# The first up linear as 64-row matmuls in the two halves of the TensorE array

**Profiler page.** The page is one execution under the profiler, slowest core; times in us unless marked ns, Lnnn a source line. Parts: engine busy times, 40 slices in busy tenths (PEclk is TensorE's granted clock), DMA queues, the critical chain, the costliest instruction groups (busy, mean ns, idle before and its releaser), DMA issues.

```text
span 1344.0 us, 17461 instructions
## 1 busy us (share of the span) xinstructions
PE 1328.5 (99%) x6892; PEld 1105.3 (82%) x6892; DVE 826.2 (61%) x1171; ACT 628.5 (47%) x911; POOL 54.6 (4%) x73
## 2 busy tenths in 40 slices
PE   9999999999999999999999999999999999999998
PEld 7787877888888888889988778788898888888886
DVE  5679875685554443334535544444877866666897
ACT  6646768453333333223424555333734333434764
POOL 0000000000001111111000000000000500000000
PEclk9999999999999999999999999999999999999999
DMA  9834412323357677776232212233604625333764
GB/s 375 312 124 149 147 49 86 136 95 141 141 188 190 176 191 178 197 187 170 90 110 66 76 63 71 71 95 116 197 17 168 263 94 141 110 97 115 220 205 139
DMA packets 55152, 193.46 MB, mean 144 GB/s; under 512 B 6368, under 2 KB 8672, under 8 KB 53664
## 3 DMA queue, kind: packets, MB, share of 16 engines
q1 hardware_dynamic: 46448, 156.04, 34.8%
q0 software_dynamic: 8624, 36.31, 10.8%
HBM read 184.46 MB, written 28.05 MB: 158 GB/s over the span
## 4 chain that ended last, share of the span: by engine, by line
PE 92%; DVE 4%; ACT 2%; issue 1%; DMA 0%; SPq 0%; DVEq 0%; ACTq 0%
PE banks L681 25%; PE banks L685 25%; PE banks L682 25%; PE banks L1438 3%; PE banks L1437 3%; PE banks L1436 3%; PE banks L1002 1%; PE banks L845 1%; PE banks L856 1%; PE banks L985 1%; PE banks L848 1%; PE banks L1257 1%; PE banks L1293 1%; DVE w_lo L2079 1%; PE banks L973 1%
## 5 line engine op out<-in xcount | busy, mean ns | idle before, releaser
L681 PE MATMUL banks<-h_hi,w_hi 128*128 128x512 f32 (+1 forms) x1248 | 469.7, 378 | 1.0 <-DVE w_lo L2079 0.5
L682 PE MATMUL banks<-h_hi,w_lo 128*128 128x512 f32 (+1 forms) x1248 | 465.2, 374 | 0.0
L685 PE MATMUL banks<-h_lo,w_hi 128*128 128x512 f32 (+1 forms) x1248 | 460.4, 375 | 0.8 <-DVE h_lo L2433 0.2
L2079 DVE TENSOR_TENSOR w_lo<-raw_w,w_hi 128x1024 fp32r<-128x1024 f32 (+2 forms) x215 | 252.4, 1180 | 238.5 <-ACT w_hi L1474 238.3
L1474 ACT ACTIVATE w_hi<-raw_w 128x1024 fp32r<-128x1024 f32 (+2 forms) x215 | 214.6, 1003 | 193.2 <-PE banks L685 168.7
L681 PEld LDWEIGHTS banks<-h_hi,w_hi 128*128 128x128 f32 x1248 | 234.8, 188 | 47.7 <-issue 6.1
L682 PEld LDWEIGHTS banks<-h_hi,w_lo 128*128 128x128 f32 x1248 | 235.0, 188 | 40.5
L685 PEld LDWEIGHTS banks<-h_lo,w_hi 128*128 128x128 f32 x1248 | 231.4, 188 | 44.9 <-DVE h_lo L2433 1.7
L681 PE MATMUL banks<-a_hi,w_hi 128*128 128x512 f32 (+1 forms) x198 | 72.5, 366 | 0.0
L682 PE MATMUL banks<-a_hi,w_lo 128*128 128x512 f32 (+1 forms) x198 | 72.3, 365 | 0.0
L685 PE MATMUL banks<-a_lo,w_hi 128*128 128x512 f32 (+1 forms) x198 | 72.3, 365 | 0.0
(11 more groups left out here) (353 smaller groups left out, 1911.6 us busy)
## 6 DMA issues: line engine op xcount, KB each, us to landing
raw_w<-in_w_ffn_up SPq DMA_DIRECT2D x44, 512.0 KB, 4.4
raw_w<-in_w_up SPq DMA_DIRECT2D x44, 512.0 KB, 4.0
down_sums<-in_w_down POOLq DMA_DIRECT2D x40, 512.0 KB, 5.3
raw_w<-down_sums SPq DMA_DIRECT2D x25, 512.0 KB, 4.2
raw_w<-in_ada_rows SPq DMA_DIRECT2D x24, 512.0 KB, 4.1
early<-in_ada_turned SPq DMA_DIRECT2D x8, 1024.0 KB, 17.9
raw_w<-in_w_gates SPq DMA_DIRECT2D x16, 512.0 KB, 3.2
raw_w<-in_w_ffn_down SPq DMA_DIRECT2D x16, 448.0 KB, 4.1
```

Source lines behind the costliest of these rows:

```text
L681: e.matmul(dst, lhs_hi, rhs_hi, start=first, stop=False)
L682: e.matmul(dst, lhs_lo, rhs_hi, start=False, stop=False)
L685: return e.matmul(dst, lhs_hi, rhs_lo, start=False, stop=last)
L2079: e.tensor_tensor(lo[:, 0:n], raw[:, i % RAW, 0:n], hi[:, 0:n].bitcast(F32), ALU.subtract).then_inc(s_lo, 1)
```

**Old kernel.**

| | before |
|---|---|
| median of 3 runs | 1345.18 us (1345.04 to 1346.07) |
| span of the profiled execution | 1344.0 us |
| PE (TensorE matmul) busy | 1328.5 us, 99% of the span, 6892 matmuls |
| PEld (TensorE weight load) busy | 1105.3 us, 82%, 6892 loads |
| VectorE busy | 826.2 us, 61% |
| ScalarE busy | 628.5 us, 47% |
| chain that ended last | PE 92%, VectorE 4%, ScalarE 2% |
| granted TensorE clock | 0.9 or more of full speed in each of 40 slices |

**Computes.**

```python
def _conv_ffn(h, w_up, conv_w, conv_b, w_down):
    gate, up = jnp.split(h @ w_up, 2, axis=-1)
    gate = _dwconv(gate, conv_w, conv_b)
    return (jax.nn.silu(gate) * up) @ w_down

def first_block(...):
    ...
        h2 = _modulate(_rmsnorm(x, norm2_g[l]), mod_l[3], mod_l[4])
        x = x + mod_l[5] * _conv_ffn(h2, ffn_w_up[l], ffn_conv_w[l], ffn_conv_b[l], ffn_w_down[l])
```

**Modification.**

`linears_by_rows` takes the place of `linear` for the 41 blocks of the first up linear from the fourth on. Each of the 24 matmuls of a block becomes two of 64 rows (64 of the 128 input features): one with the low partitions, in one half of the array, one with the high partitions, in the other half. Low and high steps alternate; the high rows of a block come nine chunk steps (`lag`) behind its low rows, so they run beside low rows of the next block, which adds into another bank. The high rows begin on a bank when a semaphore says that its low rows are done, and a block's weight tile is counted as used after its high rows.

```diff
--- before.py
+++ after.py
@@ -547,6 +547,7 @@
         s_y2, s_y2_sq, s_y2_bias, s_y2_root, s_y2_f, s_y2_scaled, s_x_turned, s_x_moved, s_gain_row = (
             semaphore(n) for n in ("y2", "y2_square", "y2_bias", "y2_root", "y2_factor", "y2_scaled", "x_turned", "in_x_moved",
                                    "in_gain_row"))
+        s_low_rows = Count(s_sg_turned, 2)
         s_x3 = Count(s_x2_v, 2 * KC)
         s_y2_copied, s_y2_joined, s_w_apart, s_w_moved = Count(s_zval, 2 * AC), Count(s_gate_raw, 2 * AC), Count(s_zexpw, 2 * AC), Count(s_vmid, 32)
         W_MOVES = 2 * PER_PRODUCT * len(SUMMED) + 2 + PER_PRODUCT
@@ -696,6 +697,33 @@
             def tile_of(t):
                 e.wait_ge(s_lo, t + 1)
                 return kept_at(t)[0]
+
+            def linears_by_rows(t, count, place, src_hi, src_lo, lag=KC + 1):
+
+                def steps(part, n):
+                    i, j = divmod(n, KC)
+                    (hi, lo), b, w = kept_at(t + i)[0], place(i), slice(j * P, (j + 1) * P)
+                    if part is low and j == 0:
+                        tile_of(t + i)
+                        free(b)
+                    elif part is high and j == 0:
+                        e.wait_ge(*s_low_rows.at(i + 1))
+                    for lhs, rhs in ((hi, src_hi), (lo, src_hi), (hi, src_lo)):
+                        done = e.matmul(bank[b][:, :], lhs[part, w], rhs[part, j, :], start=(part is low and j == 0 and lhs is hi and rhs is src_hi),
+                                        stop=(part is high and j == KC - 1 and rhs is src_lo), skip_group_check=True)
+                        if part is high and j == KC - 1 and rhs is src_lo:
+                            done.then_inc(s_used, 1)
+                        elif part is low and j == KC - 1 and rhs is src_lo:
+                            done.then_inc(s_low_rows.sem, 1)
+                        yield
+
+                for n in range(count * KC + lag):
+                    both = ([steps(low, n)] if n < count * KC else []) + ([steps(high, n - lag)] if n >= lag else [])
+                    for _ in zip(*both):
+                        pass
+                    for rest in both:
+                        for _ in rest:
+                            pass
 
             def linear_steps(t, n_tiles, b, src_hi, src_lo, ready=None, need=None):
 
@@ -1134,11 +1162,15 @@
             half_linear(tiles[2], places[2], 0, h_hi, h_lo)
             for t, b in zip(tiles, places):
                 half_linear(t, b, 1, h_hi, h_lo, at=HALF, ready=(h_two.hi.sem, h_two.lo.sem), need=second_ready, done=s_used)
-            for o in range(2 * FC):
-                b = (turn + o) % 6
-                if o >= 3:
-                    linear(W["up"] + o, 1, b, h_hi, h_lo)
-                freed[b] = (s_up_act, o // 2 + 1) if o % 2 else (s_up_conv, o // 2 + 1)
+            def place_of_up(i):
+                o = 3 + i
+                if o >= 6:
+                    freed[(turn + o) % 6] = (s_up_act, o // 2 - 2) if o % 2 else (s_up_conv, o // 2 - 2)
+                return (turn + o) % 6
+
+            linears_by_rows(W["up"] + 3, 2 * FC - 3, place_of_up, h_hi, h_lo)
+            for o in range(2 * FC - 6, 2 * FC):
+                freed[(turn + o) % 6] = (s_up_act, o // 2 + 1) if o % 2 else (s_up_conv, o // 2 + 1)
             turn = (turn + 2 * FC) % 6
             for o in range(KC - 1):
                 b = (turn + o) % 6
```

**After the run.** The kernel now needs 1.0% more time.

| | before | after |
|---|---|---|
| median | 1345.11 us | 1358.79 us (4 runs, 1358.40 to 1359.09) |
| ratio to before | 1 | 1.010, 95% interval 1.0086 to 1.0114 |
| span of the profiled execution | 1344.0 us | 1357.4 us |

The kernel became 13.7 us slower, over twice the 6.1 us that were forecast. The page of the profile after: span, busy time of TensorE, and the chain that ended last by engine and by line (L712 is the matmul of `linears_by_rows`).

The account below looks back on a forecast made before the run. The prediction took the pace of TensorE's matmuls to bound the up linear, with no waits. Pairing gains nothing and the lag adds 6.1 us: 1345.2 + 6.1, about 1351.5 us, range 1341 to 1363 us.

Parts of the forecast that it names:

- whole and half rows at one pace: Up linear: a pair of 64-row matmuls takes the 227 ns of one 128-row matmul, 984 slots as before, nothing gained.
- 6.1 us of fill: Up linear: one half idle for nine steps at either end, 9 x 3 x 227 ns = 6.1 us, all on the chain.
- The strongest way to a faster kernel: Up linear: pairs every 213 ns win 13.1 us against 6.1 us, about 1338 us; chance of faster 0.2.
- the fixed 13 ns of a matmul: Up linear: some 13 ns per matmul that do not depend on the columns, expected to stay, once per pair.
- the weight tiles would fit, by under a microsecond: Up linear: place free about 1 us into a 5.4 us block, splits 1.04 and 1.22 us; tight for every second tile.
- a bare possibility: Up linear: a stall on weight tiles was called possible, with no size given.
- its likeliest case: Whole kernel: slower, with chance 0.62; the sum gave about 1351.5 us.

**Why the prediction was right in direction and too small by more than half.**

The prediction gave 1351.5 us: whole and half rows at one pace, plus 6.1 us of fill. Measured were 1358.79 us. The slowdown of 13.7 us has two main causes of about the same size. Both follow from the distance of nine chunk steps between the low and the high rows of a block; no run changed that distance. One is the fill and drain, in which one half of the array stands idle, about 6.2 us. The other is that each weight tile is held for a block longer, which turned a loop through the ring of raw buffers into seven waits of TensorE, about 7.4 us: with the modulation rows moved from that ring to two buffers of their own, and all 41 blocks still by rows, the kernel took 1351.39 us and not 1358.79 us.

- **The pace stays at 227 ns.** That two halves run at once, and that a pair costs what one matmul of 128 rows cost, was right: six pairs started in 1.36 us after, as did six whole matmuls before. The Trainium skill, TensorE: Matmul & The Clock Gate, section "Measured speedup vs the span model", gives a pack of tiles the time of one matmul plus about 4 ns for each further tile. This trace agrees that the pair takes the time of one: in the middle of the stage both halves stand in one row, started within 0.01 us of each other. The distance between pairs, 227 ns, shows no 4 ns on top. The prediction had read this pace off attention matmuls of 256 columns, and assumed that they stream as long as 512 columns do here. No run tests that; the pace came out right.
- **Nothing is hidden by the other half.** The strongest way to a faster kernel had the fixed 13 ns of a matmul vanish behind the other half's streaming, with a pair every 213 ns. The pairs came every 227 ns, and a half beside an idle half kept the same pace (three of them in 0.68 us, between the two stretches of a kernel that did the last 21 blocks in two). So the 13 ns go with each half, not with the pair, and nothing was won against the fill.
- **The fill of 6.1 us was about right.** 41 blocks of 8 steps became 337 steps. Without the waits the loss was 6.2 us (1351.39 against 1345.18 us), with only the last 21 blocks changed 6.4 us, and with those in two stretches another 5.1 us. That the first two lie so near 6.1 us is in part luck: some 0.4 us of them, an estimate from the starts at either end of the stage, is the passage between whole and half rows, which the sum did not have, and the fill itself was a little shorter.
- **The step that failed: the weight tiles would fit, by under a microsecond.** It said that a place comes free about 1 us into the block before the one that wants it, added the split into high and low part (1.04 and 1.22 us) and the activation's work, and expected that to fit. It left out the load that the split waits for. Where that load is there in time, the estimate holds: with the rows in their own buffers the tighter tile was ready 0.75 us before its block. But the load of the raw tile was not free to start early: it stood in the queue behind a row of modulation weights, whose buffer VectorE emptied only after the low part of the tile before. So the load's 4.80 us became part of the loop, and the turn that was followed took 12.12 us where two blocks need 10.88 us. Seven such waits, worth 7.4 us, were named as a bare possibility, without a price, and stand in no term of the sum.
- **The sign was there before.** ScalarE already waited seven times for these loads in the kernel before, 9.0 us in sum between 315 and 400 us. It cost nothing there, because the tightest tile was still ready 4.7 us before its block; a place that comes free a block of 5.4 us later uses that up.
- **The range held the time**, 1358.79 us between 1341 and 1363 us, but by its width alone: no sum of the prediction leads to that time, and its likeliest case was under half of the loss.

**What to carry to other kernels.**

Two half-array matmuls of the same columns take the place of one whole matmul at the same pace; splitting a full product into two halves of the array's rows therefore wins nothing here, and the offset between the halves is paid once per stretch as idle halves. Anything that holds a buffer longer has to be priced around the whole loop that refills it: the place, the split, whoever must empty the load ring, the load itself. A wait of a helper engine for a load, harmless in the old profile, is the place to look first, since it shows a loop that has only the old slack to spare.

**What the runs showed of the hardware that was not expected.**

Passing from matmuls of 128 rows to matmuls of 64 rows and back costs about 0.2 us each time, as two longer distances between starts. Going in, the first 64-row matmul started at 292.91 us, 0.21 us after the 256-column matmul before it (these come every 0.12 us), and the next at 293.25 us, 0.34 us later and not 0.23. Going out, the first whole matmul started at 529.34 us, 0.32 us after the last half one, and the next at 529.67 us, 0.33 us later. The same distances stand in the trace of the kernel without waits (0.21 and 0.34, 0.32 and 0.33 us).

A half on its own, beside an idle half, goes no faster than a pair: where the last 21 blocks were done in two stretches, three such matmuls took 0.68 us between the stretches.

The two halves do not keep the order of the program between them. At the seam of those two stretches the first low-row matmul of the second started at 462.81 us, ahead of the last three high-row matmuls of the first, which stand before it in the program; the last of these, the one that counts its tile as used, started at 463.48 us. These three shared slots of 227 ns make 0.7 us, an estimate, of the 1.0 us by which the second fill was shorter than 6.1 us.
